# The last loads of a streamed weight matrix, each issued as two transfers of 120 and 8 partitions

**Profile.** The page is one execution under the profiler, slowest core; times in us unless marked ns, Lnnn a source line. Parts: engine busy times, 40 slices in busy tenths (PEclk is TensorE's granted clock), DMA queues, the critical chain, the costliest instruction groups (busy, mean ns, idle before and its releaser), DMA issues.

```text
span 264.2 us, 2245 instructions; the slowest of 8 cores (261.5 to 264.2 us)
## 1 busy us (share of the span) xinstructions
PE 202.2 (77%) x867; PEld 77.8 (29%) x867; DVE 86.6 (33%) x184; ACT 50.9 (19%) x96; POOL 4.0 (2%) x15
## 2 busy tenths in 40 slices
PE   0799299999999899999628594896656676766575
PEld 0234123344433435466302121221111222211124
DVE  0064999522032839894161203110100020100004
ACT  1346122242554213330200004100000000100000
POOL 2100010000000000000000000000000000000000
PEclk9999569999999999999968889599999999999999
DMA  6999999999999999999999999999999999999981
GB/s 162 286 346 352 321 358 316 322 355 345 339 339 321 314 330 329 344 342 330 347 350 344 354 344 345 340 327 319 325 356 338 344 349 334 355 341 347 345 296 60
DMA packets 13725, 85.93 MB, mean 325 GB/s; under 512 B 1638, under 2 KB 2318, under 8 KB 5137
## 3 DMA queue, kind: packets, MB, share of 16 engines
q1 hardware_dynamic: 13252, 85.27, 95.4%
q0 software_dynamic: 112, 0.27, 0.5%
q10 hardware_dynamic: 350, 0.25, 0.4%
HBM read 85.50 MB, written 0.27 MB: 325 GB/s over the span
## 4 chain that ended last, share of the span: by engine, by line
DMA 47%; PE 40%; DVE 6%; ACT 4%; issue 1%; SPq 0%; ACTq 0%
PE bank L737 14%; DMA ring<-w_out 12%; DMA ring<-w_ffn_up 12%; DMA ring<-w_down_end 11%; DMA ring<-w_down 10%; PE bank L778 3%; PE bank L748 3%; PE bank L777 3%; DMA V<-in_rows 3%; PE bank L776 2%; DVE u L560 2%; PE bank L819 2%; PE bank L820 2%; PE bank L874 1%; PE bank L744 1%; PE bank L930 1%
## 5 line engine op out<-in xcount | busy, mean ns | idle before, releaser
L737 PE MATMUL bank<-ring,u 128*64 128x512 f32 (+2 forms) x288 | 65.6, 572 | 18.4 <-DMA ring<-w_ffn_up 9.6
L534 DVE CUSTOM_DVE_ANT_0 junk<-ring,csilu,lane 128x1024 f32<-128x1024 f32 x32 | 41.0, 1281 | 11.7 <-DMA ring<-w_ada 11.2
L737 PEld LDWEIGHTS bank<-ring,u 128*64 128x64 f32 x288 | 24.4, 140 | 56.5 <-issue 20.1
L737 PE MATMUL bank<-ring,fT 128*64 128x512 f32 (+1 forms) x136 | 21.6, 450 | 10.6 <-DMA ring<-w_down 10.2
L714 DVE TENSOR_TENSOR sg<-sg,bank 128x512 f32<-128x512 f32 (+1 forms) x3 | 1.9, 642 | 52.7 <-ACT sg L511 52.7
L513 ACT ACTIVATE fT<-bank 128x512 f32<-128x512 f32 (+1 forms) x3 | 1.7, 562 | 75.7 <-PE bank L1024 75.7
L737 PE MATMUL bank<-ring,csb 128*64 128x512 f32 x64 | 15.5, 605 | 0.0
L737 PEld LDWEIGHTS bank<-ring,fT 128*64 128x64 f32 x136 | 8.1, 136 | 23.5 <-DMA ring<-w_down 12.0
L776 PE MATMUL bank<-ring,u 128*128 128x256 f32 x16 | 6.6, 500 | 5.2 <-DVE grow L564 5.2
L737 PE MATMUL bank<-ring,oAT 128*64 128x512 f32 x16 | 5.3, 815 | 6.9 <-DMA ring<-w_br 6.9
L386 ACT ACTIVATE u<-u,mod,gs 128x512 f32<-128x512 f32 x8 | 6.5, 814 | 20.6 <-DVE gs L541 19.9
(11 more groups left out here) (181 smaller groups left out, 183.2 us busy)
## 6 DMA issues: line engine op xcount, KB each, us to landing
ring<-w_ada SPq DMA_DIRECT2D x16, 1024.0 KB, 17.8
ring<-w_down SPq DMA_DIRECT2D x9, 1024.0 KB, 29.4
ring<-w_gate SPq DMA_DIRECT2D x8, 1024.0 KB, 18.0
ring<-w_ffn_gate SPq DMA_DIRECT2D x8, 1024.0 KB, 32.9
ring<-w_ffn_up SPq DMA_DIRECT2D x8, 1024.0 KB, 32.6
ring<-w_ga SPq DMA_DIRECT2D x4, 1024.0 KB, 10.9
ring<-w_gb SPq DMA_DIRECT2D x4, 1024.0 KB, 12.0
ring<-w_br SPq DMA_DIRECT2D x4, 1024.0 KB, 20.7
```

Of the source, the lines that this page charges most:

```text
L534: product = nc.vector.tensor_tensor_reduce(out=junk[:], in0=w[:, n * D:(n + 1) * D], in1=csilu[:], scale=1.0, scalar=bcol[:, b_at + at + k ...
L737: last = mm(dst[half * T:(half + 1) * T, 0:n], left, w[:, half * n:(half + 1) * n], start=start, stop=stop)
```

**Old kernel.**

- time, median of 3 runs: 266.06 us (265.51 to 267.44)
- profiled execution, its span: 264.2 us (cores 261.5 to 264.2 us)
- TensorE busy: 202.2 us, 77%
- VectorE busy: 86.6 us, 33%
- ScalarE busy: 50.9 us, 19%
- DMA over the span: 85.93 MB, mean 325 GB/s
- the SyncE queue's packets: 95.4% of 16 engines' span
- chain that ended last: DMA 47%, TensorE 40%, VectorE 6%, ScalarE 4%
- of it, loads of `w_down_end`; of `w_down`: 11%; 10%

**Task.**

```python
    u = rms_norm(h, g_ffn[l]) * (1.0 + scale2) + shift2
    f = (jax.nn.silu(u @ w_ffn_gate[l]) * (u @ w_ffn_up[l])) @ w_ffn_down[l]
    h = h + gate2 * f
```

**Patch.** Each of the five loads named `down_end` and `down_last` is issued as two, one of partitions 0 to 119 and one of partitions 120 to 127, both adding 16 to the buffer's semaphore. `arrived` counts the added increments. The bytes, the buffers and the products stay as they are.

```diff
 PIECE = HALF // DOWN_PIECES
+SHORT = 120
...
         ORDER = stream_order()
+        SPLIT = ("down_end", "down_last")
         place = {(n, i): at for at, (n, i, _, _) in enumerate(ORDER)}
...
             at = place[name, i]
-            return slab_in[at % RING], 16 * (at // RING + 1)
+            twice = sum(ORDER[b][0] in SPLIT for b in range(at % RING, at + 1, RING))
+            return slab_in[at % RING], 16 * (at // RING + 1 + twice)
...
-                sp.dma_start(ring[:, at % RING, 0:width], weights[name][i]).then_inc(slab_in[at % RING], 16)
+                if name in SPLIT:
+
+                    for lanes in (slice(0, SHORT), slice(SHORT, P)):
+                        sp.dma_start(ring[lanes, at % RING, 0:width], weights[name][i][lanes, :]).then_inc(slab_in[at % RING], 16)
+                else:
+                    sp.dma_start(ring[:, at % RING, 0:width], weights[name][i]).then_inc(slab_in[at % RING], 16)
```

**Effect.** The kernel now needs 1.2% more time.

The changed kernel took 269.09 us (median of 6 runs, 267.87 to 270.13) against 265.78 us (265.02 to 267.44) for the kernel before: ratio 1.0115, 95% interval 1.0082 to 1.0148. It is 3.3 us slower. In the profiled executions the median span of the eight cores grew from 263.2 to 265.5 us.

What follows compares the result with a forecast made beforehand. The prediction took weight arrival, held back by a few late DMA engines, to bound the end. Weighing 1.5 us gained, nothing, or 0.8 us lost, it took 266.1 - 0.8 = 265.3 us, range 263.6 to 267.2.

Steps and rivals of the forecast that it cites:

- What bounds the end: At the kernel's end: arrival of weights bounds it, waits running from w_down to w_down_end, whose third block lands at 259.48 us.
- The five added issues have slack: On SyncE: five more issues of 2 to 3 us at most; present ones land 25 to 33 us after starting.
- 120 rows go to 15 engines: In the split loads: 120 rows go to 15 engines, the other 8 rows to the eight lowest engines.
- an engine moves its share at 20.3 GB/s however the rows are dealt: Last five loads: at 20.3 GB/s an engine, a freed one ends about 6 us earlier, eight others 0.8 us later.
- The sum: Estimate for the end: engine shares at the mean rate, w_down landing at 255 us, then about 5 us of products.
- The gain from a freed engine: At the end: if the freed engine is a late one, compute ends near 260 instead of 261.5 us, gaining 1.5 us.
- its three cases: For the end: freed engine late, 1.5 us gained; another as late remains, unchanged, or 0.8 us longer with a row more.
- The late engines: After about 256.5 us: most of 16 engines have ended, a few late ones hold the last block back about 3 us.
- The way to the other side: Last loads: a late engine among the eight taking rows, cost more by small packets and doubled issues: 267.5 us.

**Why the prediction was wrong.**

The prediction was 265.3 us, within 263.6 to 267.2, with a chance of 0.05 for slower by over 1%. Measured were 269.09 us, 1.15% slower.

**The main cause.** The five last loads, cut at partition 120, move at about three quarters of the rate of whole ones. Their 4 KB packets took 267 ns instead of 199 on average, and a busy DMA engine of core 7 moved 14.6 GB/s from 250 to 255 us instead of 19.8. What decides is which partitions a load covers. A pair of kernels that differ in nothing else shows it: with only partitions 0 to 63 of the last five loads the kernel took 275.81 us and the 4 KB packets 294 ns, with only partitions 32 to 95 it took 270.80 us and 184 ns. The same loads cut by columns instead, with all 128 partitions in both parts, cost nothing (ratio 1.0009, interval 0.9985 to 1.0032). That the engines meet at the same entries of SBUF, because their shares of such a load lie differently over its partitions, is the reading that fits and is not shown directly.

**What bounds the end: right.** The prediction had the kernel end behind the arrival of its last weights. The slower packets therefore went into the time: in core 7 the last products began 1.9 us later. In five of the eight cores the last load waited for was a whole w_down block in place of a piece behind it.

**The five added issues have slack: right.** With one transfer a block of partitions 0 to 119 alone, hence no added issue, the kernel took 268.23 us where the one before took 265.24, the same ratio 1.0115. With three transfers a block (112, 8 and 8 rows) it took 268.09.

**120 rows go to 15 engines: right, and beside the point.** The 35 added packets fit 15 and 8 engines. That is also what the Trainium skill states, "DMA: Bandwidth & Descriptors", section on why a DMA increments its semaphore by 16, and the trace agrees. But 112 and 16 rows, on 16 engines each (80 added packets), took 268.18 us, just as long.

**The step that failed: an engine moves its share at 20.3 GB/s however the rows are dealt.** The sum gave each engine its bytes at the mean rate of the kernel before, so that only the number of rows an engine gets could matter. The rate fell to 15.3 GB/s (4096 bytes in 267 ns). It fell to about that (261 to 267 ns) also with partitions 0 to 119 alone and with cuts into 112 and 16, 64 and 64, or 112, 8 and 8 rows; of the loads by fewer than 128 partitions only that of 32 to 95 kept the rate (184 ns). The whole loads under way beside them were held back too: their 8 KB packets that started from 250 to 254 us took 536 ns on average of all cores, against 372 before. With partitions 0 to 63 alone even their average over the last 35 us rose, to 405 ns.

The typical packets show the sharing best. The median 4 KB packet took 159 ns before and with partitions 32 to 95 alone, 259 in the changed kernel, and 307 with partitions 0 to 63 alone, nearly twice 159.

The Trainium skill has a rule that bears on it, in "DMA: Bandwidth & Descriptors", section "The descriptor swizzle": in a load of 128 partitions each engine writes one port of SBUF (such an entry), its share being two groups of four rows 32 apart. The Trainium skill's page "SBUF — State Buffer", section "Door 1: The DMA port swizzle", gives the map: partitions 4 apart step from port to port, 32 apart share one, 64 apart use another. If the engines get consecutive rows, it follows that the 16 shares of rows 0 to 63 meet two by two at eight ports, and that those of rows 32 to 95 have 16 ports for 16 engines. The packets agree: medians of 307 and 159 ns. The same page of the Trainium skill, section "Can I just issue two DMAs to hit both halves?", says that only a transfer across all 128 partitions reaches all 16 ports; the rows 32 to 95 moved as fast as whole loads (184 against 199 ns), and there the measurement decides. That the shares of such loads are consecutive rows is inferred from this pair; no row lists which partitions an engine wrote.

**The gain from a freed engine: sized too large.** The sum took about 5 us of products after the last w_down block had landed, and 1.5 us to win. In core 7 of the kernel before, at a granted clock of 1.00, these products took 6.5 us (254.99 to 261.5); the same 72 products took 5.45 us at that clock where nothing held them up, so with that block still landing at 255 us, as the sum had it, no more than about 1 us was to be won. In a kernel with only partitions 32 to 95 of the last loads, hence half of their bytes and no crowding, the time was still that of the kernel before (ratio 1.0019, interval 0.9995 to 1.0043). There TensorE worked in the slowest core through its last 80 products, three transposes and a copy by ScalarE in 10.0 us without a wait for a load, at a granted clock of 0.81. The prediction also gave no weights for its three cases (1.5 us won, nothing, 0.8 us lost); 0.8 us on balance needs more than half of the weight on the best one.

**The late engines: read in the main rightly, of no use.** Before, the weight packets of core 7 move 51 GB/s from 258 to 259 us and 23 GB/s in the next; a 4 KB packet takes 159 ns there, 25.8 GB/s. So two engines were late, and one of them by a microsecond more. The 56 to 66 GB/s after 259 us, which the prediction took for late engines too, are mostly the stores of the output. Which engines were late wasn't found.

**The way to the other side: right side, wrong reason.** The prediction named small packets and doubled issues on a late engine as what could make it slower, 267.5 us. Neither was needed: with the 120 rows alone, no 8-row transfer and no added issue the loss was whole.

**What to carry to other kernels.**

Cut a load to SBUF by columns rather than by partitions if it runs when DMA is the bound: two transfers of all 128 partitions cost nothing here, and five loads cut by partitions, 2 MB of 85 MB, cost 3 us. If a load has only 64 rows, where they begin matters: 32 to 95 did as well as a whole load, while 0 to 63 took 294 ns instead of 184 for 4 KB. Read the DMA row as rate over busy share. A share near one at two thirds of the rate meant here that packets took longer each, and then to leave out 1/16 of the bytes (120 rows alone) gained nothing, and to leave out half of them in the wrong place cost 5.7 us.

**What was not expected of the hardware.**

- Loading half of the rows slowed the kernel: with partitions 0 to 63 alone it took 275.81 us, against 270.09 with all of them. The crowded loads slow those in front of them: 8 KB packets of whole loads averaged 405 ns over the last 35 us against 379 in the kernel before and 386 with partitions 32 to 95.
- The size of the loss hardly depended on how the partitions were cut: 120 and 8, 120 alone, 112 and 16, 64 and 64, and 112, 8 and 8 have ratios of 1.0112 to 1.0122, and 4 KB packets of 261 to 267 ns. Why these agree so closely stays open.
